# Where the full-array matmuls of a grouped mixture of experts stand: spread through both stages, or gathered in two blocks of the down stage

## The edit

All windows are now gathered one at a time, 128 columns wide, four fills for each, and two windows are kept. Those of pair j + 2 are filled in back(j): two fills behind chunk 1 and two behind chunk 3, each time followed at once by the combinations of two chunks, which take four banks in place of two (the two of the front among them). No full-array matmul stands in a front any more. The fills of window 1 and the four transposed gate fills stand in one block behind front(0). Four PSUM banks take the combinations, so front(j) waits until VectorE has added chunk 2 of back(j - 2).

```diff
-GATHERS = {0: (0, 1), 1: (1, 1), 2: (2, 3), 5: (5, 3)}
-GATHER_FILLS = {0: (0, 4), 1: (4, 8), 2: (12, 28), 5: (28, 44)}
-GATE_FILLS = (8, 12)
-X_FILLS = 44
-STEP_1 = [("front", 1, h) for h in range(FRONT_HALVES)] + [("back", 0, h) for h in range(4)]
-STEPS_3_4 = [(kind, j, 2 * h + 1) for kind, j, n in (("back", 2, 4), ("front", 4, 8), ("back", 3, 4)) for h in range(n)]
-FILL_PLACES = [("front", 0, 4 * i + 3) for i in range(4)] + STEP_1 + STEPS_3_4
-FILLS_IN = {place: 4 + n for n, place in enumerate(FILL_PLACES)}
...
+PER_WINDOW = 4
+GATE_FILLS = (2 * PER_WINDOW, 3 * PER_WINDOW)
+X_FILLS = (PAIR_COUNT + 1) * PER_WINDOW
+
+def first_fill(j):
+    return j * PER_WINDOW if j < 2 else (j + 1) * PER_WINDOW
...
+        comb_banks = [comb_bank, pp[0:2], pp[0:2], comb_bank]
...
         def window(j):
-            s = j % 4
-            return xg[s // 2][:, :, s % 2 * WIN:(s % 2 + 1) * WIN]
+            return xT[:, :, j % 2 * WIN:(j % 2 + 1) * WIN]
 
         def x_bank(n):
-            return pb[0] if n in (1, 3) else pb[3]
+            return pb[(3, 0)[n % 2]]
...
                     for c in range(WO_CHUNKS):
-                        copy_fill_in("back", j, 2 * c)
                         act.wait_ge(slots_free, freed(l, UNIT_AT["back", j] + 2 * c + 1))
                         act.activation(yb[:, c * NW:(c + 1) * NW], y_bank[c % 2][:, :], ACT.Copy).then_inc(y_copied, 1)
-                        copy_fill_in("back", j, 2 * c + 1)
+                        if c % 2 == 1 and j + 2 < PAIR_COUNT:
+                            for f in (c - 1, c):
+                                copy_fill(first_fill(j + 2) + f)
...
-                    for i in range(per):
-                        k = f * per + i
+                    for i in range(4):
+                        k = f * 4 + i
                         for t in range(TILES):
-                            last = mm(x[:, i * cols:(i + 1) * cols], xs[:, t, k * P:(k + 1) * P],
-                                      hot[:, t, j * WIN:j * WIN + cols], start=(t == 0), stop=(t == TILES - 1))
+                            last = mm(x[:, i * WIN:(i + 1) * WIN], xs[:, t, k * P:(k + 1) * P],
+                                      hot[:, t, j * WIN:(j + 1) * WIN], start=(t == 0), stop=(t == TILES - 1))
...
-                    for bank in (gate_bank, up_bank):
+                    for t, bank in enumerate((gate_bank, up_bank)):
+                        if j >= 2:
+                            wait_added(j - 2, 2, t)
...
-                                if kk % 2 == 1:
-                                    fill_in("front", j, h)
-                                    h += 1
...
                     pe.wait_ge(y_copied, l * (PAIR_COUNT * WO_CHUNKS) + n + 1)
...
+                    if c == 1:
+                        pe.wait_ge(h_ready, l * PAIR_COUNT + min(j + 2, PAIR_COUNT))
                     for t in range(TILES):
-                        if n:
-                            pe.wait_ge(acc_added, l * (PAIR_COUNT * WO_CHUNKS * TILES) + n * TILES - 1 + t)
-                        mm(comb_bank[t][:, :], gT[:, j, t * P:(t + 1) * P], yb[:, c * NW:(c + 1) * NW],
+                        if c >= 2:
+                            wait_added(j, 3 - c, t)
+                        elif c == 0 and j:
+                            wait_added(j - 1, 3, t)
+                        mm(comb_banks[c][t][:, :], gT[:, j, t * P:(t + 1) * P], yb[:, c * NW:(c + 1) * NW],
                            start=True, stop=True).then_inc(comb_filled, 1)
...
-                            if kk % 2 == 1:
-                                fill_in("back", j, 2 * c + kk // 2)
-                        if c:
+                        if c % 2 == 1:
+                            for f in (c - 1, c):
+                                if j + 2 < PAIR_COUNT:
+                                    fill(first_fill(j + 2) + f)
                             combine(j, c - 1)
-                    combine(j, WO_CHUNKS - 1)
+                            combine(j, c)
...
-                for n in range(4):
+                for n in range(PER_WINDOW):
                     fill(n)
                 front(0)
+                for n in range(PER_WINDOW, GATE_FILLS[1]):
+                    fill(n)
```

More of the change, by code:

```diff
@@ L85 @@
 assert LAYER_UNITS % RING == 0
-FRONT_HALVES, BACK_HALVES = FRONT_UNITS, BACK_UNITS
-GATHERS = {0: (0, 1), 1: (1, 1), 2: (2, 3), 5: (5, 3)}
-GATHER_FILLS = {0: (0, 4), 1: (4, 8), 2: (12, 28), 5: (28, 44)}
-GATE_FILLS = (8, 12)
-X_FILLS = 44
-STEP_1 = [("front", 1, h) for h in range(FRONT_HALVES)] + [("back", 0, h) for h in range(4)]
-STEPS_3_4 = [(kind, j, 2 * h + 1) for kind, j, n in (("back", 2, 4), ("front", 4, 8), ("back", 3, 4)) for h in range(n)]
-FILL_PLACES = [("front", 0, 4 * i + 3) for i in range(4)] + STEP_1 + STEPS_3_4
-FILLS_IN = {place: 4 + n for n, place in enumerate(FILL_PLACES)}
[L97 to L103, removed]
+PER_WINDOW = 4
[3 more added lines that the diff above has]
+    return j * PER_WINDOW if j < 2 else (j + 1) * PER_WINDOW
 TRI = 3 * P
@@ L278, in trunk @@
         ln_g, ln_b = proj[:, 0:D_MODEL], proj[:, D_MODEL:2 * D_MODEL]
-        xg = [xT[:, :, :], proj[:, 2 * D_MODEL:4 * D_MODEL].rearrange("p (k s) -> p k s", k=KT)]
         hot = proj[:, 4 * D_MODEL:5 * D_MODEL].rearrange("p (t s) -> p t s", t=TILES)
@@ L701, in copy_fill @@
                         return
[L702 to L716, removed]
-                def front(j):
[L720 to L724, removed]
+                    f = n % PER_WINDOW
+                    j = n // PER_WINDOW - (n >= GATE_FILLS[1])
+                    act.activation(window(j)[:, 4 * f:4 * f + 4, :], x[:, :].rearrange("p (k s) -> p k s", k=4),
+                                   ACT.Copy).then_inc(xw_act, 1)
+                def front(j):
+                    act.wait_ge(slots_free, freed(l, UNIT_AT["front", j] + FRONT_UNITS // 2 - 1))
+                    act.activation(sg, gate_bank[:, :], ACT.Exp, scale=-1.0).then_inc(gate_exp, 1)
                 def turn(j):
@@ L733, in back @@
                     for c in range(WO_CHUNKS):
-                        copy_fill_in("back", j, 2 * c)
                         act.wait_ge(slots_free, freed(l, UNIT_AT["back", j] + 2 * c + 1))
                         act.activation(yb[:, c * NW:(c + 1) * NW], y_bank[c % 2][:, :], ACT.Copy).then_inc(y_copied, 1)
-                        copy_fill_in("back", j, 2 * c + 1)
-                for n in range(4):
+                        if c % 2 == 1 and j + 2 < PAIR_COUNT:
+                            for f in (c - 1, c):
+                                copy_fill(first_fill(j + 2) + f)
+                for n in range(PER_WINDOW):
                     copy_fill(n)
                 front(0)
+                for n in range(PER_WINDOW, GATE_FILLS[1]):
+                    copy_fill(n)
                 for j in range(1, PAIR_COUNT):
@@ L982, in fill @@
                     if n >= 2:
-                        wait_copied(pe, l, n - 2 if n < 4 else n - 1)
+                        wait_copied(pe, l, n - 2)
                     if GATE_FILLS[0] <= n < GATE_FILLS[1]:
@@ L993, in fill @@
                         return
[L994 to L997, removed]
+                    f = n % PER_WINDOW
+                    j = n // PER_WINDOW - (n >= GATE_FILLS[1])
+                    if n in (0, PER_WINDOW):
                         pe.wait_ge(hot_ready, l * 3 + j + 1)
-                    for i in range(per):
-                        k = f * per + i
+                    for i in range(4):
+                        k = f * 4 + i
                         for t in range(TILES):
-                            last = mm(x[:, i * cols:(i + 1) * cols], xs[:, t, k * P:(k + 1) * P],
-                                      hot[:, t, j * WIN:j * WIN + cols], start=(t == 0), stop=(t == TILES - 1))
+                            last = mm(x[:, i * WIN:(i + 1) * WIN], xs[:, t, k * P:(k + 1) * P],
+                                      hot[:, t, j * WIN:(j + 1) * WIN], start=(t == 0), stop=(t == TILES - 1))
                     last.then_inc(xw_filled, 1)
-                def fill_in(kind, j, h):
-                    if (kind, j, h) in FILLS_IN:
-                        fill(FILLS_IN[kind, j, h])
                 def wait_unit(u):
@@ L1019, in front @@
                         pe.wait_ge(h_ready, l * PAIR_COUNT + j)
-                        if j in GATHERS:
-                            wait_copied(pe, l, GATHER_FILLS[j][1] - 1)
+                        wait_copied(pe, l, first_fill(j) + PER_WINDOW - 1)
                     x = window(j)
-                    h = 0
-                    for bank in (gate_bank, up_bank):
+                    for t, bank in enumerate((gate_bank, up_bank)):
+                        if j >= 2:
+                            wait_added(j - 2, 2, t)
                         for q in range(CHUNK_UNITS):
@@ L1045, in turn @@
                     pe.wait_ge(h_ready, l * PAIR_COUNT + j + 1)
+                    if j == 0:
```

(16 more changed lines are left out.)

## The program it belongs to

```python
def grouped_moe(x, w_router, w_gate, w_up, w_down):
    ...
    hg = jnp.einsum('bsd,edf->bsef', x, w_gate)
    hu = jnp.einsum('bsd,edf->bsef', x, w_up)
    act = jax.nn.silu(hg) * hu * gates[..., None].astype(x.dtype)
    return jnp.einsum('bsef,efd->bsd', act, w_down)

def reference(x, ...):
    for l in range(DEPTH):
        proj = jnp.einsum('bsd,dn->bsn', x, w_in[l])
        ...
        mix = jnp.einsum('bsm,md->bsd', jnp.concatenate([y_sb, y_ret, y_dsa], axis=-1), w_o[l])
        x = layer_norm(DEEPNORM_ALPHA * x + mix, ln1_g[l], ln1_b[l])
        ffn = grouped_moe(x, w_router, w_gate[l], w_up[l], w_down[l])
        x = layer_norm(DEEPNORM_ALPHA * x + ffn, ln2_g[l], ln2_b[l])
    return x
```

## Baseline

| | before |
|---|---|
| time, median of 3 | 2155.18 us (2154.76 to 2155.69) |
| the profiled execution's own time, and its span | 2154.64 us, 2152.6 us |
| TensorE busy, share of the span | 1983.9 us, 92% |
| weight units of the experts, either layer | 192 of 1024 KB |
| matmuls of the fronts (L1034) in both layers | x2048, 462.6 us busy |
| matmuls of the backs (L1072) | x1024, 235.8 us busy |
| combinations (L1059) | x256, 124.3 us busy |
| fills (L1002) | x512, 135.1 us busy |
| PE waits in 560 to 1060 us for weights (ring) | 20.4 us for w_up, 12.1 us for w_down, 1.4 us for w_gate |

### Its profile

How to read it: one execution, slowest core, us unless ns; L and a number is a source line. 1 busy time by engine, 2 the same in 40 slices (tenths; PEclk the granted TensorE clock), 3 DMA queues, 4 the chain that set the end, 5 groups by cost and what they waited for, 6 DMA issues and landing times.

```text
span 2152.6 us, 20051 instructions
## 1 busy us (share of the span) xinstructions
PE 1983.9 (92%) x7228; PEld 897.0 (42%) x7229; DVE 456.2 (21%) x890; ACT 290.5 (13%) x621; POOL 34.3 (2%) x40
## 2 busy tenths in 40 slices
PE   7999999998899989888899999999969998998885
PEld 3545554444533333322254555544445332333221
DVE  2131100312501111111321311003152011111115
ACT  2111330101011011000121114201011100110001
POOL 0000002000000000000000000020000000000000
PEclk9999999999799999999999999999979999999998
DMA  8433333353498999999944333334436899999994
GB/s 340 171 127 123 132 109 129 114 198 117 191 394 326 421 421 397 377 421 421 391 168 144 130 117 118 137 117 160 154 118 277 351 369 421 409 363 423 421 421 176
DMA packets 78028, 555.07 MB, mean 258 GB/s; under 512 B 9536, under 2 KB 9920, under 8 KB 11488
## 3 DMA queue, kind: packets, MB, share of 16 engines
q1 hardware_dynamic: 74304, 538.08, 63.3%
q10 hardware_dynamic: 3136, 11.97, 1.5%
q0 software_dynamic: 480, 3.61, 0.4%
HBM read 551.53 MB, written 2.10 MB: 257 GB/s over the span
## 4 chain that ended last, share of the span: by engine, by line
issue 64%; PE 25%; DMA 7%; DVE 2%; POOL 2%; ACT 0%; SPq 0%; ACTq 0%; POOLq 0%; DVEq 0%
PE pp L1034 7%; PE pp L820 5%; PE pb L1072 5%; DMA ring<-in_w_down 4%; PE pb L1002 3%; PE pp L1059 3%; DMA ring<-in_w_up 2%; PE pp L806 2%; DMA proj<-in_in_b 1%; POOL yT L560 0%; POOL proj L564 0%; POOL yT L561 0%; POOL yT L562 0%; DVE xs L1543 0%; DVE xs L1541 0%
## 5 line engine op out<-in xcount | busy, mean ns | idle before, releaser
L806 PE MATMUL pp<-ring,xT 128*128 128x512 f32 (+1 forms) x1536 | 655.8, 583 | 7.6 <-DMA ring<-in_w_in 7.0
L806 PEld LDWEIGHTS pp<-ring,xT 128*128 128x128 f32 x1536 | 289.3, 191 | 327.6 <-issue 307.6
L1034 PE MATMUL pp<-ring,proj 128*64 128x512 f32 x1024 | 229.2, 596 | 39.9 <-DMA ring<-in_w_up 37.0
L1072 PE MATMUL pb<-ring,ra 128*64 128x512 f32 x1024 | 235.8, 602 | 26.3 <-DMA ring<-in_w_down 24.5
L1034 PE MATMUL pp<-ring,xT 128*64 128x512 f32 x1024 | 233.4, 598 | 5.3 <-DMA ring<-in_w_up 4.4
L820 PE MATMUL pp<-ring,yT 128*128 128x512 f32 x512 | 223.7, 599 | 9.3 <-ACT yT L665 6.7
L1473 DVE TENSOR_TENSOR yT<-yT,pp 128x512 f32<-128x512 f32 x128 | 87.8, 688 | 326.4 <-PE pp L1059 326.4
L1034 PEld LDWEIGHTS pp<-ring,proj 128*64 128x64 f32 x1024 | 76.9, 137 | 186.5 <-issue 186.5
L820 PEld LDWEIGHTS pp<-ring,yT 128*128 128x128 f32 x512 | 98.2, 192 | 132.3 <-issue 129.2
L1072 PEld LDWEIGHTS pb<-ring,ra 128*64 128x64 f32 x1024 | 72.8, 137 | 179.3 <-issue 179.3
L1002 PE MATMUL pb<-proj,xs 128*128 128x128 f32 (+1 forms) x512 | 135.1, 407 | 2.3 <-DVE proj L1416 2.3
(11 more groups left out here) (224 smaller groups left out, 982.1 us busy)
## 6 DMA issues: line engine op xcount, KB each, us to landing
ring<-in_w_gate SPq DMA_DIRECT2D x128, 1024.0 KB, 11.4
ring<-in_w_up SPq DMA_DIRECT2D x128, 1024.0 KB, 9.6
ring<-in_w_down SPq DMA_DIRECT2D x128, 1024.0 KB, 13.6
ring<-in_w_in SPq DMA_DIRECT2D x88, 1024.0 KB, 4.8
ring<-in_w_o SPq DMA_DIRECT2D x32, 1024.0 KB, 4.8
ring<-in_w_in SPq DMA_DIRECT2D x8, 656.0 KB, 18.6
kvup<-in_w_kv_up ACTq DMA_DIRECT2D x2, 1536.0 KB, 6.2
xs<-in_x SPq DMA_DIRECT2D x2, 1024.0 KB, 8.4
```

Source lines behind the costliest of these rows:

```text
L806: last = mm(pp[2 * (c % 2) + t][:, 0:w], xT[:, k, t * P:(t + 1) * P], w_slice(slot, kk, w), start=(k == 0), stop=(k == KT - 1))
L1034: last = mm(bank[rows, :], x[:, k, rows], w_slice((u + side) % RING, kk), start=(k == 0), stop=(k == KT - 1))
L1072: last = mm(y_bank[c % 2][rows, :], hT[:, kk * P + side * SIDE:kk * P + (side + 1) * SIDE], w_slice((u + side) % RING, kk), start=(kk == 0 ...
```

## Timing with the edit

The kernel now needs 0.52% less time.

| | before | after |
|---|---|---|
| time, median of 11 runs each | 2155.18 us (2154.7 to 2157.75) | 2145.04 us (2139.18 to 2150.7) |
| ratio, 95% interval | | 0.9948 (0.9937 to 0.9958) |
| span of the profiled execution, mean granted clock of TensorE as a share of full speed | 2152.6 us, 0.976 | 2143.2 us, 0.973 |

The kernel is 10.1 us faster, half a per cent, where some 44 us were forecast. The sign holds; the time lies outside the range of 2103 to 2130 us.

What follows compares the result with a forecast made beforehand. Weight transfers at 421 GB/s were taken to bound the experts' stage once the ring no longer kept them back. Most of the 49 us lost in both layers, less some 5 us, gave about 2111 us, range 2103 to 2130 us.

Steps and rivals of the forecast that it cites:

- The sign: Whole kernel: faster after the change, chance 0.93, against same 0.03 and slower 0.04.
- What bounds the stage: Experts' stage: weight transfers at 421 GB/s set the time except where full rings lose 24.5 us in this layer.
- What TensorE needs for a pair: Experts' pair: TensorE needs about 58 us, a little under the 59.8 us of its transfers.
- The estimate of 3 us saved by longer runs and fewer switches: Experts' pair: fewer full-array switches and long runs of halves save TensorE 3 us from 61.3 us.
- The block behind the first front: Behind the first front: the ring may fill there, taking some 5 us off the gain.
- The ring of 8 slots (20 us) absorbs the blocks: Experts' stage: 8 slots, 20 us, cover the blocks, so transfers stay at full rate to both layers' ends.
- The rival of the prediction: Each pair's two blocks: stalls over 3 us for copies, additions or gate chain; near 2165 us, slower 0.04.

## Review

### Why the prediction was right about the sign and wrong about the size

**What bounds the stage: right.** The forecast said that the weights' transfers set the time of the experts' stage wherever they are not kept back, and that before the change a full ring (its 8 slots of 1024 KB all holding weights) kept them back by 24.5 us in a layer. A kernel with the narrow fills of the change, but two of each pair's four moved into the up stage (the front), and with the transfers at 419 to 421 GB/s through nearly all of the stage took 2113.67 us, 0.9796 of before, close to the 2111 us that the forecast gave to the change itself.

**What TensorE needs for a pair: right.** The forecast was 58 us. By start-to-start times in the trace after, 192 half-array instructions at 7.01 us for 32 take 42.1 us, 64 of fills at 3.68 for 32 take 7.4 us, sixteen of combinations at 3.53 for 8 take 7.1 us and the transposes 0.5 us: 57.1 us, under the 59.8 us of the transfers. The estimate of 3 us saved by longer runs and fewer switches was a little short: 61.3 us with the switches of before became 57.1, 4.2 us less. A run of 8 halves took 1.87 us up to the next group before, 0.234 us each, and in runs of 32 they take 0.219 us each. The Trainium skill, TensorEngine Tiling (Array Packing), Key Properties, says that changing the tiling mode drains TensorE; by that rule fewer changes save time, and these two numbers agree.

**The block behind the first front: right.** Some 5 us were taken off for it. The ring did fill there, and the transfers lost 1.9 us in the first layer (600 to 620 us, 381 GB/s) and 2.6 us in the second (1660 to 1680 us, 367 GB/s).

**"The ring of 8 slots (20 us) absorbs the blocks": this step failed, and it is the main cause of the missing 34 us.** The forecast set the ring's 20 us of transfers against the blocks of two fills and two combinations, 7.2 us each in the trace. But the ring must carry the difference of the two sides over the whole pair. In the kernel after, everything that frees no slot stands in the back, and the front takes 16 units in 28 us, which the transfers bring in 40 us. Once a pair, from the end of the back's last halves, no slot is freed for 11.2 us (two fills, two combinations, the turn, the first quarter of the gate). The transfers stopped after 10.0 of them, which is four units at 421 GB/s: half of the ring was already filled when the gap began. In the pair measured the stop is worth 3.1 us; then the front empties it and TensorE waits up to 2.7 us at a time. A pair takes 62.75 us though TensorE needs 57.1 and the transfers 59.8. In total the transfers lost 18.7 us in the first layer and 19.2 us in the second, where 24.5 and 24.6 us were lost before: 11.2 us gained, 10.1 us measured. Of the 37.9 us lost only about 5 were allowed for; the remaining 33 us are nearly all of the 34 us by which the forecast was off.

Three runs show that it is this. With one of the 8 slots left unused and nothing else changed, the kernel took 2186.26 us, 41.2 us more. With all fills in the back, one behind each chunk, and the combinations in their old order, it took 2141.06 us; with two of the four fills of each pair moved from there into the front, 2113.67 us. The matmuls are the same in both; 27.4 us hang on the place of two fills, and the transfers lost 33.3 us in the first of these runs and 5.3 us in the second.

**Why 8 slots are fewer than they look.** Two slots are held by the pair of units in work, and a freed slot brings no bytes at once: freed at about 675.4 us, it was followed by the first bytes at about 676.5 us, and the rate was above 400 GB/s again from 677.7 us on (windows of 0.3 us). The Trainium skill, DMA: Bandwidth & Descriptors, Anatomy of one DMA, says that the wait on a semaphore is done by the issuing sequencer, ahead of the transfer; the 1.1 us without a byte behind the freed slot agree. In the windows around the stop this delay shows only where the ring had run full; while other transfers are under way they hide it.

**The rival of the prediction: wrong.** It had each pair stall at its blocks for copies, additions or the gate chain by over 3 us. In the trace after no such wait exceeds 1.0 us, and it comes once, at the end of the layer (ScalarE's last copy of the hidden rows).

**A rival found afterwards: narrow fills cost as much as was won.** The fills' busy time fell from 135.1 to 125.9 us, as they stand in longer runs, and two kernels with the same narrow fills in other places (one behind each chunk of the back; two in the front and two in the back) took 2133.56 and 2113.67 us. The second kept TensorE busy 6.4 us longer with fills and 7.3 us longer with combinations than the kernel after, and was 31.4 us faster. So it is not that.

The numbers for the check that was left out stood in the trace before: a front is 128 half-array instructions, 1.87 us for eight, 29.9 us at most, and its 16 units take 39.9 us of transfers. The Trainium skill, Perfetto Trace Analysis, Optimization Strategy, reads a gap that repeats through a stretch, on the engine that should be saturated, as a possible sign that there is too little room for the next tile. The stop of the transfers once in a pair is of that kind, and the kernel with seven slots, 41.2 us slower, agrees.

### What to carry to other kernels

In this kernel the ring had to be measured against the swing of what is taken from it over a whole period, not against the longest block. To try elsewhere: put the work that takes no weights where weights are consumed fastest, in the front here, even at the price of more switches. When both sides of a ring wait in the same period (transfers stopped once, TensorE waiting a little later), neither is the limit; here the order was, and whether a deeper ring would have done as well was not run. A small test is to take one slot away: here the time rose by about a unit's transfer (2.5 us) or a little more for each of 14 stops, a sign that the ring was what bound.

### What was not expected of the hardware

A lower clock follows some of the longer waits. After a wait of 2.07 us at 702 us the granted clock of the kernel after stood at 0.70 and 0.50 (the lower of the two levels, 1.2 GHz, in the second) in two windows of 2 us, and 32 half-array instructions took 8.78 us in place of 7.09:

```profile
704.00:706.00 2.00, 1.85 (x6) 0.70 (x8) 0.00 (x0) 0.00 (x0) 0.00 (x0) 0.70 1.00 418
706.00:708.00 2.00, 2.00 (x8) 0.80 (x6) 0.00 (x0) 0.00 (x0) 0.00 (x0) 0.50 1.02 426
```

Yet a longer wait of 2.65 us at 641 us was followed by a group at full speed (3.65 us for 16), so the length of the last wait alone does not decide it. The kernel after also scatters more than the one before, over 11.5 us in 11 runs against 3.1 us (6.4 us in the 7 runs of the kernel before beside the experiments), and its slowest run, 2150.7 us, had the lowest granted clock, 0.969, its runs of 2139.18 and 2139.47 us 0.975 and 0.976. Whether the clock makes that scatter or only goes along with it is open.
